# Transposes by DMA in place of TensorE, and another order of side work, in a hybrid attention encoder

**Profiler page.** The page is one execution under the profiler, slowest core; times in us unless marked ns, Lnnn a source line. Parts: engine busy times, 40 slices in busy tenths (PEclk is TensorE's granted clock), DMA queues, the critical chain, the costliest instruction groups (busy, mean ns, idle before and its releaser), DMA issues.

```text
span 3909.6 us, 105949 instructions; the slowest of 8 cores (3900.1 to 3909.6 us)
## 1 busy us (share of the span) xinstructions
PE 3309.0 (85%) x43328; PEld 2135.6 (55%) x43328; DVE 1699.5 (43%) x3851; ACT 3151.7 (81%) x3606; POOL 1748.7 (45%) x2257
## 2 busy tenths in 40 slices
PE   5579899957689988577689999999999999999986
PEld 2345555524355555344356666666666666666653
DVE  3346666525356665345334333333333333333322
ACT  4278888833488888444399999999999999999995
POOL 4736655436546654366434333243332443324412
PEclk9899999979799999799899999999999999999998
DMA  8300111033000110244100000000000000000000
GB/s 266 119 20 32 37 56 31 29 114 106 22 31 31 36 56 23 73 142 128 38 21 32 7 26 32 31 32 7 26 32 32 32 7 26 32 31 32 13 12 34
DMA packets 72758, 184.29 MB, mean 47 GB/s; under 512 B 8160, under 2 KB 24928, under 8 KB 72160
## 3 DMA queue, kind: packets, MB, share of 16 engines
q1 hardware_dynamic: 72288, 177.51, 13.9%
HBM read 124.52 MB, written 52.95 MB: 45 GB/s over the span
## 4 chain that ended last, share of the span: by engine, by line
PE 44%; ACT 22%; DVE 15%; POOL 11%; issue 5%; DMA 2%; SPq 0%; DVEq 0%; POOLq 0%; ACTq 0%
ACT R L862 21%; PE ps L742 13%; PE ps L763 10%; PE ps L708 8%; PE ps L760 8%; PE ps L717 4%; DVE mix L1077 3%; POOL sm L454 2%; DVE sv L1008 2%; DVE Osb L996 2%; DVE R L1044 1%; ACT th L872 1%; DVE R L922 1%; POOL S L471 1%; POOL S L474 1%
## 5 line engine op out<-in xcount | busy, mean ns | idle before, releaser
L862 ACT ACTIVATE R<-ps 128x1024 bf16<-128x1024 f32 x3072 | 2869.5, 1063 | 279.8 <-PE ps L742 275.7
L760 PE MATMUL ps<-VA,R 128*128 128x65 bf16 x12288 | 1413.4, 194 | 89.7 <-DVE Osb L996 87.6
L763 PE MATMUL ps<-VB,R 128*128 128x129 bf16 x12288 | 1478.1, 220 | 0.0
L760 PEld LDWEIGHTS ps<-VA,R 128*128 128x128 bf16 x12288 | 1049.3, 97 | 611.2 <-issue 505.2
L763 PEld LDWEIGHTS ps<-VB,R 128*128 128x128 bf16 x12288 | 1110.3, 97 | 109.8 <-issue 1.6
L742 PE MATMUL ps<-R,kT 64*128 64x256 bf16 x12288 | 1005.2, 273 | 83.5 <-ACT R L862 70.6
L451 POOL TENSOR_SCALAR sm<-sm 128x2 f32<-128x2 f32 (+2 forms) x384 | 82.9, 216 | 1596.4 <-DVE dsc L1105 1367.7
L742 PEld LDWEIGHTS ps<-R,kT 64*128 64x128 bf16 x12288 | 452.5, 94 | 330.8 <-issue 162.9
L708 PE MATMUL ps<-wqg_bf,hTq 128*128 128x512 bf16 x2048 | 577.9, 384 | 29.1 <-DVE sv L1008 20.2
L996 DVE COPY Osb<-ps 128x388 f32<-128x388 f32 x256 | 143.8, 562 | 680.0 <-PE ps L763 679.9
L1008 DVE COPY sv<-ps 128x512 f32<-128x512 f32 x256 | 177.1, 692 | 597.1 <-PE ps L708 585.1
(11 more groups left out here) (86 smaller groups left out, 3072.6 us busy)
## 6 DMA issues: line engine op xcount, KB each, us to landing
xr<-xs SPq DMA_DIRECT2D x96, 512.0 KB, 5.4
ys<-xr SPq DMA_DIRECT2D x64, 512.0 KB, 2.9
mix<-xs SPq DMA_DIRECT2D x32, 512.0 KB, 4.8
hsc<-hTq SPq DMA_DIRECT2D x64, 256.0 KB, 2.5
hTq<-hsc SPq DMA_DIRECT2D x64, 256.0 KB, 3.6
qbf<-rope SPq DMA_DIRECT2D x64, 128.0 KB, 2.1
VB<-wqg SPq DMA_DIRECT2D x16, 512.0 KB, 6.1
tabQ<-rope SPq DMA_DIRECT2D x64, 128.0 KB, 4.0
```

Of the source, the lines that this page charges most:

```text
L760: pe.matmul(ps[:, 3072 + qt * 65:3072 + (qt + 1) * 65], lhsT=e[:, ca:ca + 128], rhs=VA[:, tile, ua, 0:65], start=(kb == 0 and kk == 0 and ...
L763: ins = pe.matmul(ps[:, 3202 + qt * 129:3202 + (qt + 1) * 129], lhsT=e[:, cb:cb + 128], rhs=VB[:, tile, i, 0:129], start=False, stop=(kb = ...
L862: ins = act.activation(out=E[g % 4], in_=ps[:, sl * 512:sl * 512 + 1024], func=AF.Exp, scale=0.125)
```

**Timings so far.**

| what | value |
|---|---|
| time, median of 3 runs | 3907.16 us (3906.38 to 3908.16) |
| the profiled execution | 3911.09 us; span of its slowest core 3909.6 us |
| PE, ACT, POOL, DVE busy | 3309.0 (85%), 3151.7 (81%), 1748.7 (45%), 1699.5 (43%) us |
| spans of the 8 cores | 3900.1 to 3909.6 us, clock 0.958 to 0.963 |
| hsc<-hTq, 256 KB, issue to landing | 2.5 us |
| xr<-xs, 512 KB, issue to landing | 5.4 us |

**Task.**

```python
h = rmsnorm(x, g_norm)                       # D_MODEL = 1024
qa, ka, va, ga, qb, kb, vb, gb = split(h @ w_in)
# group A: 8 query heads, 2 key heads of 64, RMS-normalised, 2-D rotary
# group B: 4 differential heads (two maps of 64 each, values of 128), 1-D rotary
oa = softmax(qa @ ka.T / 8) @ va * silu(ga)
ob = rmsnorm((softmax(q1 @ k1.T / 8) - lam * softmax(q2 @ k2.T / 8)) @ vb) * (1 - lam_init) * silu(gb)
y  = rmsnorm(x + concat([oa, ob]) @ w_out, g_final)
```

**Patch.** All transposes become DMA transposes issued by SP: of h into hTq, of the keys into kT, of the queries into qT, of the mix into mixT, which gets a second buffer for the last block. The identity, the transposes on PE and the copies behind them (ACT's of h, DVE's of keys, queries and mix) go. A block has 12 side units in place of 14 to 16, three in each quarter of a block, spread by a table over its double steps. In the keys' stage DVE does keys_a ahead of the scaling of the input two tiles on, and PE waits for each piece of the reloaded weights by itself.

```diff
@@ -30,6 +30,11 @@
 C_MH = 56
+SPREAD = {8: [0, 0, 0, 1, 1, 1, 2, 2] + [3, 3, 3, 4, 4, 4, 5, 5] + [6, 6, 6, 6, 7, 7, 7, 7],
+          16: [0, 0, 1, 1, 2, 2, 3, 4] + [5, 5, 6, 6, 7, 7, 8, 9] + [10, 10, 11, 11, 12, 13, 14, 15]}
...
@@ -86,29 +91,34 @@
         self.prologue = [unit(k, 0, t, 0, b) for k, t, b in (
-            ("QA", 0, 7), ("QB", 0, 0), ("QA", 1, 1), ("QB", 1, 2), ("QT", 0, 3), ("QT", 1, 4))]
+            ("QA", 0, 7), ("QB", 0, 0), ("QA", 1, 1), ("QB", 1, 2))]
         self.units = []
...
                 todo += [("GA", 0, 0), ("GA", 0, 1), ("GB", 0, 0), ("GB", 0, 1)]
+            nxt = [("QA", b + 1, 0), ("QB", b + 1, 0), ("QA", b + 1, 1), ("QB", b + 1, 1)]
+            out = [("O", b - 1, t, hf) for t in range(2) for hf in range(2)]
+            slots = range(12)
+            if b == 0:
+                todo += nxt if self.nb > 1 else []
+            elif b + 1 < self.nb:
+                todo += nxt[0:2] + out[0:2] + nxt[2:4] + out[2:4]
+            else:
+                todo += out
+                slots = [3, 4, 7, 8]
             if b + 1 < self.nb:
-                todo += [("QA", b + 1, 0), ("QB", b + 1, 0), ("QA", b + 1, 1), ("QB", b + 1, 1)]
-            if b >= 1:
-                todo += [("MT", b - 1, 0), ("O", b - 1, 0, 0), ("O", b - 1, 0, 1),
-                         ("MT", b - 1, 1), ("O", b - 1, 1, 0), ("O", b - 1, 1, 1)]
-            if b + 1 < self.nb:
-                todo += [("QT", b + 1, 0), ("QT", b + 1, 1)]
                 todo += [("GA", b + 1, 0), ("GA", b + 1, 1), ("GB", b + 1, 0), ("GB", b + 1, 1)]
             done = [unit(*x) for x in todo]
-            skip = 4 if b == self.nb - 1 and b else 0
-            for m in range(8 * len(done)):
-                st = b * self.nst + (m + 8 * skip) * self.nst // (8 * (16 if b else 14))
-                self.plan[st].append((done[m // 8], m % 8))
+            w = self.nst // 4
+            for j, x in zip(slots, done):
+                for k in range(8):
+                    m = j % 3 * 8 + k
+                    st = SPREAD[w][m] if w in SPREAD else m * w // 24
+                    self.plan[b * self.nst + j // 3 * w + st].append((x, k))
             self.units += done
         e = self.nb - 1
-        self.tail = [unit("MT", e, 0, 0, 7), unit("O", e, 0, 0, 0), unit("O", e, 0, 1, 1),
-                     unit("MT", e, 1, 0, 2), unit("O", e, 1, 0, 3), unit("O", e, 1, 1, 4)]
+        self.tail = [unit("O", e, 0, 0, 7), unit("O", e, 0, 1, 0), unit("O", e, 1, 0, 1), unit("O", e, 1, 1, 2)]
         self.unit1 = count["all"]
...
@@ -195,7 +204,7 @@
     S2 = sb("S2", [128, 2048], BF16)
-    mixT = S2[:, 0:1024].rearrange("p (c t) -> p c t", c=8)
+    mixT = [S2[:, i * 1024:(i + 1) * 1024].rearrange("p (c t) -> p c t", c=8) for i in range(2)]
     b1 = [S2[:, 1024 + i * 512:1536 + i * 512].bitcast(F32).rearrange("p (t c) -> p t c", t=2) for i in range(2)]
...
@@ -337,11 +344,12 @@
                     if i < 2:
-                        sp.wait_ge(v_set, 3)
+                        sp.wait_ge(v_set, 2)
                 elif i < 2:
...
                 else:
-                    sp.wait_ge(s_side, sq.unit0)
+                    for t in range(2):
+                        sp.wait_ge(d_mT[t], 16 * sq.blk0)
                 r0 = sq.base + T * 128
...
@@ -349,7 +357,8 @@
                 elif sq.idx:
-                    sp.wait_ge(s_side, sq.unit0)
+                    for t in range(2):
+                        sp.wait_ge(d_qT[t], 16 * sq.blk0)
                 sp.dma_start(out=tabK[T % 4], in_=rope_d[T * 128:(T + 1) * 128, :]).then_inc(d_tk[T % 4], 16)
...
@@ -358,7 +367,7 @@
                 for k in range(8):
-                    sp.dma_start(out=wkv[:, k, :], in_=wsc[:, k, :]).then_inc(d_wr, 16)
+                    sp.dma_start(out=wkv[:, k, :], in_=wsc[:, k, :]).then_inc(d_wr[k], 16)
             for T in range(min(4, sq.nt)):
...
@@ -368,18 +377,39 @@
                 stage(1)
+            def turn_h(T):
+                g = sq.tile0 + T
+                sp.wait_ge(s_h, g + 1)
+                if g >= 4:
+                    sp.wait_ge(s_p3, g - 3)
+                    sp.wait_ge(d_hs[T % 4], 16 * (g // 4))
+                sp.dma_start_transpose(out=hTq[:, (T % 4) // 2, T % 2, :, :], in_=h[T % 2]).then_inc(d_hT[T % 4], 16)
+            def turn_k(T):
+                g = sq.tile0 + T
+                sp.wait_ge(s_kq, g + 1)
+                sp.dma_start_transpose(out=kT[:, :, T * 128:(T + 1) * 128], in_=kbf[T % 2]).then_inc(d_kT[T % 2], 16)
             npc = 2
+            for T in range(min(2, sq.nt)):
+                turn_h(T)
             for T in range(sq.nt):
...
                     load_tab(T + 3)
-                sp.wait_ge(s_hev, sq.tile0 + T + 1)
+                sp.wait_ge(d_hT[T % 4], 16 * ((sq.tile0 + T) // 4 + 1))
                 sp.dma_start(out=hsc[sq.tile0 + T], in_=hTq[:, (T % 4) // 2, T % 2, :, :]
                              ).then_inc(d_hs[T % 4], 16)
+                if T >= 1:
+                    turn_k(T - 1)
+                if T + 2 < sq.nt:
+                    turn_h(T + 2)
                 while sq.idx == 0 and npc < min(16, (T + 1) * wq_per + 2):
...
                     npc += 1
+            turn_k(sq.nt - 1)
...
@@ -411,6 +441,25 @@
+            def turn_q(b, t):
+                sp.wait_ge(s_qf, 4 * (sq.blk0 + b) + 2 * t + 2)
+                if b >= 2:
+                    sp.wait_ge(s_qk, sq.it0 + (b - 1) * 2 * sq.nst)
+                sp.dma_start_transpose(out=qT[:, b % 2, :, t * 128:(t + 1) * 128], in_=qbf[:, t, :]
+                                       ).then_inc(d_qT[t], 16)
+            def turn_mix(b, t):
+                gb = sq.blk0 + b
+                if t == 0:
+                    sp.wait_ge(s_ma, 8 * (gb + 1))
+                    sp.wait_ge(s_mb, 4 * (gb + 1))
+                    if b:
+                        sp.wait_ge(s_side, sq.find("O", b - 1, 1, 1).u + 1)
+                elif b + 1 < sq.nb:
+                    sp.wait_ge(s_side, sq.find("O", b, 0, 1).u + 1)
+                dst = mixT[1 if t and b + 1 == sq.nb else 0]
+                sp.dma_start_transpose(out=dst, in_=mix[:, b % 2, t, :]).then_inc(d_mT[t], 16)
             load_tq(0)
...
@@ -418,6 +467,8 @@
                 load_hq(1)
+            for t in range(2):
+                turn_q(0, t)
             for b in range(sq.nb):
...
@@ -425,8 +476,16 @@
                     load_res(b - 1)
+                for t in range(2):
+                    if b >= 1:
+                        turn_mix(b - 1, t)
+                    if b + 1 < sq.nb:
+                        turn_q(b + 1, t)
+                if b >= 1:
                     store_y(b - 1)
             load_res(sq.nb - 1)
+            for t in range(2):
+                turn_mix(sq.nb - 1, t)
             store_y(sq.nb - 1)
...
@@ -499,7 +558,7 @@
             if g >= 2:
-                pool.wait_ge(s_kt, g - 1)
+                pool.wait_ge(d_kT[T % 2], 16 * (g // 2))
             pool.tensor_tensor(out=kbf[j][:, 0:128].rearrange("p (h d) -> p h d", h=2),
...
@@ -571,7 +629,8 @@
                 if b >= 2:
-                    pool.wait_ge(s_side, sq.find("MT", b - 2, 1).u + 1)
+                    for t in range(2):
+                        pool.wait_ge(d_mT[t], 16 * (sq.blk0 + b - 1))
             cs = slice(512 + i * 128, 640 + i * 128)
...
@@ -625,50 +684,24 @@
     def _(pe):
-        pe.wait_ge(v_set, 1)
-        def h_transposes(sq, T):
-            g = sq.tile0 + T
...
         def keys_stage(sq):
...
                 pe.wait_ge(s_sev, sq.unit0)
-            h_transposes(sq, 0)
             for T in range(sq.nt):
                 g = sq.tile0 + T
-                if T + 1 < sq.nt:
-                    h_transposes(sq, T + 1)
-                if T == 0:
-                    if sq.idx:
-                        pe.wait_ge(d_wr, 16 * 8 * sq.idx)
-                    else:
-                        pe.wait_ge(v_wk, 4)
-                        pe.wait_ge(a_wk, 4)
-                pe.wait_ge(s_hev, g + 1)
+                if T == 0 and sq.idx == 0:
+                    pe.wait_ge(v_wk, 4)
+                    pe.wait_ge(a_wk, 4)
+                pe.wait_ge(d_hT[T % 4], 16 * (g // 4 + 1))
                 x = hTq[:, (T % 4) // 2, T % 2, :, :]
...
                 for k in range(8):
+                    if T == 0 and sq.idx:
+                        pe.wait_ge(d_wr[k], 16 * sq.idx)
                     ins = pe.matmul(ps[:, (2 + T % 2) * 512:(2 + T % 2) * 512 + 256], lhsT=x[:, k, :],
...
@@ -684,9 +717,6 @@
                 ins.then_inc(s_p3, 1)
-                if T >= 1:
-                    k_transposes(sq, T - 1)
-            k_transposes(sq, sq.nt - 1)
...
@@ -696,25 +726,15 @@
                     pe.wait_ge(d_hq[x.blk % 2], 32 * hq_loads(sq, x.blk))
-                elif x.kind == "QT":
-                    pe.wait_ge(s_qf, 4 * x.gb + 2 * x.t + 2)
-                elif x.kind == "MT":
-                    pe.wait_ge(s_ma, 8 * (x.gb + 1))
```

(89 more changed lines are left out.)

**Forecast.** The prediction took POOL to bind the keys' stage and ACT nearly to fill the long sequence's attention. From 3907 us it took 70 for keys' tiles, 88 for short-sequence attention and 4 for the long sequence: 3745 us, range 3650 to 3900.

**Outcome.** The edit saved 2.8% of the run time.

The changed kernel takes 3798.8 us against 3907.3 us: a ratio of 0.9723 (95% interval 0.9699 to 0.9746), or 108 us less. In some executions, of the kernel before as of this one, the cores of a die run at a lower clock throughout; the median over all of the changed kernel's executions, 3899.5 us, holds two such, so all times here are those of the others.

What follows compares the result with a forecast made beforehand.

Steps and rivals of the forecast that it cites:

- a ring of POOL and two DVE steps: Keys' stage: with DVE's scaling (0.92 us) and copy (0.50) out of the ring, 70 us less over all.
- an allowance for gaps: Keys' stage: POOL's 4.5 us of work a tile was taken as 5.6 us with its gaps.
- the term: Attention of the two short sequences: 5.5 us less in each of 16 blocks, 88 us.
- part of those waits: Short sequences' attention: part of PE's waits returns before other units, all in one bank, and at the block's start.
- The forecast was 4 us: Long sequence's attention: only 4 us less, with ACT busy 1903.55 of 1950 us.
- 1.3 us of the 16 engines: DMA engines, keys' stage: 416 KB more a tile cost 1.3 us at the existing rate, fitting under 5.6.
- the rival of six times slower: Keys' stage: transposing transfers six times slower than copies, a tile 10.5 us, about 4015 us in all; slower had chance 0.15.
- the sum: Whole kernel: 3907 - 70 - 88 - 4 = 3745 us.

**Why the prediction was near in the keys' stage and too high in attention.**

**The keys' tiles: right, by the order of DVE.** The forecast was a ring of POOL and two DVE steps, a tile falling from 7.2 to 5.6 us with POOL binding, and 70 us in all. Measured were 68.8 us: an average tile fell from 6.98 and 7.03 us in the second and third sequence to 5.62 and 5.70 us. That is 1.3 and not 1.6 us a tile; the 7.2 us hold in the middle of a stage, and its first and last tiles were shorter already. The 5.6 us were POOL's work of 4.5 us and an allowance for gaps for which no row was given; POOL's work came out as 4.9 us (120.42 of 140 us busy, at 5.7 us a tile) and the gaps as 0.8, so that 5.6 was met in part by luck. The main cause of this part of the gain, the larger one, is that DVE's first key part no longer stands behind the scaling of the next input (0.92 us) and the copy of turned keys (0.50 us): with that order alone, and every transpose left on PE, tiles took 5.64 and 5.68 us and the kernel 3839.4 us, 68 us less than before. With the DMA transposes but the old order they took 6.33 and 6.53 us. That PE lost 13 transposes and ACT a copy per tile is off the path.

**Attention of the short sequences: right in direction, and the term was mis-sized.** The forecast spread PE's idle time ahead of the transposes of queries (25.1 us) and of the mix (13.9 us) in a stretch of 500 us over 6.4 blocks, and counted 5.5 us in each of 16 blocks, 88 us. Measured were 63.7 us, and they lie otherwise: 38.6 us in the two first blocks (93.9 to 74.2 and 92.7 to 73.8 us) and the rest in the other 14, 1.8 us each. Of the 25.1 us of idle time ahead of the queries' transposes 19.0 were waits for POOL's queries, and by the trace 11.2 of these were one wait ahead of the first scores, at 1001.6 us, and 7.8 us one wait in the first block. A mean over a stretch with a start in it was read as the state of each block. The steady blocks of the second sequence, five before and three after (us, then PE, PEld, DVE, ACT and POOL busy, clock, DMA share, GB/s):

```profile
1098.00:1473.00 375.00, 340.14 (x4480) 219.57 (x4480) 238.73 (x520) 315.18 (x340) 227.34 (x250) 1.00 0.12 40
```

```profile
1043.00:1261.00 218.00, 198.85 (x2597) 125.50 (x2594) 140.42 (x301) 189.32 (x204) 136.38 (x150) 1.00 0.24 56
```

PE is busy 0.907 of the time before and 0.912 after, 68.0 and 66.3 us a block. A block shrinks from 75.0 to 72.7 us: 1.7 us are PE's work and only 0.6 us its idle time, although it had waited 3.4 us a block ahead of the transposes. The forecast let part of those waits come back before other units; nearly all did.

**The first blocks: a cause that the prediction had not seen.** Here two things came together. The transposes of the next block's queries came up in PE's in-order stream before POOL had rotated these queries; PE waited 7.8 us for them and then ran at a granted clock of 0.53 for 15 us. Moving them behind three gate units, on PE, brought the first blocks from 93.9 and 92.7 to 84.6 and 83.8 us. And 14 units spread over 32 double steps begin in mid-step, where each waits for DVE's copy of their common bank, 9.7 us in a block. The order of the units with four matmuls in each double step, together with the later turns, still on PE, brought them to 80.3 and 80.0 us.

**Units that begin with a double step: passed over by the prediction, and worth more than the whole gain.** With only the table of places (SPREAD) taken out of the changed kernel and the units spread evenly it took 3936.7 us, 138 us more, 5.5 us in each short block and 3.7 us in each long one. It is no gain against the kernel before, whose 16 units at four or two matmuls a step were in step already; it is what 12 units need so as not to lose.

**The long sequence.** The forecast was 4 us, since ACT is busy 1903.55 of 1950 us. Measured were 15.4 us: 4.9 in the first block and 0.7 in each of the next 14. What the 0.7 us a block are was not looked into.

**The cost on the DMA engines: mis-sized by two, and its place missed.** The forecast gave the transposes of a tile 1.3 us of the 16 engines, at the rate of the copies. At equal tiles of 5.7 us the engines' share was 0.49 without them and 1.01 with them, so they take 0.52 x 5.7 = 3.0 us for 416 KB, where 1.3 were forecast. The Trainium skill (Advanced Engine Details and Errata, X-Bar Transpose (TRN2)) states that "TRN2 transpose DMAs are as fast as regular DMAs"; here the copies had 153 GB/s at a share of 0.49, 312 GB/s at a full one, and the transposes about 140 by this estimate. With engines nearly idle, in the long sequence's attention, they added 10 GB/s (24 to 34) for 0.06 of share (0.07 to 0.13), about 170 GB/s. So the measurement decides and this case doesn't agree. It still fits under a tile, as forecast, and the rival of six times slower fell. The cost came at the edges, which the sum had left out: 16.5 us at the start, where the first transpose of h lands 20.6 us after its issue, behind the store of the weights (with the two transposes ahead of that store the first projection began at 34.3 and not 49.3 us, though 7.9 us were left of it at the first scores and 6 us at the end), and 16.1 us from the last tiles to the scores. There PE's first query unit begins 14.4, 15.8 and 15.7 us after the start of the last tile's projection, where it began after 14.1, 9.1 and 10.4 us: 12.3 of the 16.1 us. PE waits at this place for the last transpose of keys and for the reload of hT, which SP issues behind it. With the reload moved ahead of that transpose PE went on no earlier, as it then waited for the transpose; what an order that serves both would give back was not measured.

**The sum.** 3745 us was forecast and 3798.8 us measured, 54 us more. By the spans' parts, the edges' growth is 37 us of it (16.5, 16.1 and 4.8) and the short sequences' attention 24 us, less 11 us that the long one gave on top; the other 4 us are that the profiled execution of the kernel before was as much longer than its median.

**What the DMA transposes themselves brought.** With every transpose on PE and only the orders changed the kernel took 3813.2 and 3816.8 us, 94 and 91 of the 108 us. The DMA transposes, with what came along with them (12 units a block and their table, the weights awaited by the piece), give the other 14 to 18 us: 51 us in attention less 37 us at the start and the edges.

**What to carry to other kernels.**

When a change moves work to another engine and reorders what is left, price the two apart: here the order of three DVE steps and the places of the units held 91 to 94 of 108 us. When a transfer is moved up in an in-order queue, ask what now stands behind it and who waits for that. Side work that shares one PSUM bank should begin where other matmuls cover the copy of the bank; at a wrong offset it cost 8.4 us of waiting in a block that then took 78 us and not 73. Before a row's idle time is divided by the number of blocks, ask whether its longest single waits lie in the steady part or at a start.

**What the runs showed of the hardware that was not expected.**

- A DMA transpose between SBUF tiles of bf16 takes about twice as much of the DMA engines as a copy of the same bytes (about 140 against 312 GB/s at a full share in the keys' stage, about 170 in attention), and goes in small packets: those under 512 B rose from 8160 to 253904.
- It also holds the issuing queue longer: a median of 1.49 us for the transpose of h and 1.28 us for that of the keys, against 0.38 us for a plain transfer, and up to 16.69 us while the engines were loaded with the weights. In the keys' stage it lands 3.8 us (128x1024) and 4.2 us (128x640) after its issue, in attention 3.1 us (128x1024), medians all.
- One wait of PE of 7.8 us had a sequel: the granted clock was 0.53 over the 15 us after it. PE was busy 11.35 us of these; at full clock the same work would be some 6 us, an estimate by the ratio of the clocks.
